# Halo tiles padded with cleared rows to 128, so that the transposes of probabilities and query rows read 128 rows

**Trace summary.** How to read it: one execution, slowest core, us unless ns; L and a number is a source line. 1 busy time by engine, 2 the same in 40 slices (tenths; PEclk the granted TensorE clock), 3 DMA queues, 4 the chain that set the end, 5 groups by cost and what they waited for, 6 DMA issues and landing times. The chain is left out here.

```text
span 1061.8 us, 14611 instructions; the slowest of 8 cores (1035.3 to 1061.8 us)
## 1 busy us (share of the span) xinstructions
PE 944.0 (89%) x5626; PEld 832.3 (78%) x5626; DVE 670.8 (63%) x967; ACT 540.4 (51%) x1169; POOL 319.2 (30%) x390
## 2 busy tenths in 40 slices
PE   3889967999896999999999999998699978887896
PEld 3889867887785988888888888875699866676675
DVE  5878959866582244444555545554478658989864
ACT  5454427564442454444455545542456457765743
POOL 1322304064943522222233233220012134524300
PEclk9989988999898888888999999996699999999989
DMA  8422037664451100000000001100787687778775
GB/s 256 127 80 71 10 99 198 175 190 137 140 159 40 37 24 21 20 21 21 21 21 21 21 21 33 29 20 0 212 245 241 196 260 251 238 247 272 240 239 194
DMA packets 72213, 128.70 MB, mean 121 GB/s; under 512 B 7760, under 2 KB 20496, under 8 KB 71376
## 3 DMA queue, kind: packets, MB, share of 16 engines
q1 hardware_dynamic: 72144, 127.77, 40.0%
HBM read 126.70 MB, written 1.05 MB: 120 GB/s over the span
## 5 line engine op out<-in xcount | busy, mean ns | idle before, releaser
L130 DVE TENSOR_TENSOR sl_second_w_lo<-ring,sl_second_w_hi 128x1024 fp32r<-128x1024 f32 x136 | 176.6, 1311 | 71.0 <-ACT sl_second_w_hi L123 68.8
L123 ACT ACTIVATE sl_second_w_hi<-ring 128x1024 fp32r<-128x1024 f32 x136 | 142.0, 1056 | 97.8 <-DMA ring<-in_a_w_o 33.4
L142 PE MATMUL la_kv<-la_kv_w_hi,c_hi 128*128 128x256 f32 x512 | 154.6, 302 | 7.0 <-DVE la_kv_w_lo L130 7.0
L144 PE MATMUL la_kv<-la_kv_w_hi,c_lo 128*128 128x256 f32 x512 | 149.5, 292 | 0.0
L143 PE MATMUL la_kv<-la_kv_w_lo,c_hi 128*128 128x256 f32 x512 | 149.5, 292 | 0.0
L152 PE MATMUL q_banks<-q_x_both,q_query_w_hi 128*128 128x384 f32 x320 | 103.4, 389 | 9.3 <-DVE q_x_both L822 6.8
L142 PEld LDWEIGHTS la_kv<-la_kv_w_hi,c_hi 128*128 128x128 f32 x512 | 103.8, 203 | 8.2 <-DVE la_kv_w_lo L130 7.2
L144 PEld LDWEIGHTS la_kv<-la_kv_w_hi,c_lo 128*128 128x128 f32 x512 | 104.0, 203 | 0.0
L143 PEld LDWEIGHTS la_kv<-la_kv_w_lo,c_hi 128*128 128x128 f32 x512 | 104.0, 203 | 0.0
L1023 POOL TENSOR_SCALAR la_r_k<-la_r_k 128x2 f32<-128x2 f32 x64 | 28.2, 440 | 249.7 <-ACT la_k_squares L1149 249.7
L142 PE MATMUL kl_banks<-kl_latent_w_hi,kl_x_hi 128*128 128x288 f32 x256 | 81.9, 320 | 17.3 <-DVE kl_latent_w_lo L130 16.6
(11 more groups left out here) (255 smaller groups left out, 2496.9 us busy)
## 6 DMA issues: line engine op xcount, KB each, us to landing
ring<-in_b_w_in SPq DMA_DIRECT2D x64, 512.0 KB, 5.7
ring<-in_a_w_in SPq DMA_DIRECT2D x40, 512.0 KB, 5.2
ring<-in_a_w_o SPq DMA_DIRECT2D x32, 512.0 KB, 5.5
ring<-in_b_w_o SPq DMA_DIRECT2D x32, 512.0 KB, 5.8
ring<-in_a_w_ukv SPq DMA_DIRECT2D x16, 512.0 KB, 4.3
x_place<-in_x_tiles SPq DMA_DIRECT2D x6, 1024.0 KB, 5.5
ring<-in_a_w_uq SPq DMA_DIRECT2D x16, 384.0 KB, 3.9
kl_raw<-in_a_w_in SPq DMA_DIRECT2D x8, 576.0 KB, 11.3
```

The lines of the kernel that those rows point to most:

```text
L123: self.nc.scalar.activation(hi, raw, ACT.Copy).then_inc(self.hi_made, 1)
L130: self.nc.vector.tensor_tensor(lo, raw, hi.bitcast(F32), ALU.subtract).then_inc(self.lo_made, 1)
L142: nc.tensor.matmul(to, a_hi, b_hi, start=clear, stop=False, skip_group_check=True)
L144: return nc.tensor.matmul(to, a_lo, b_hi, start=False, stop=last, skip_group_check=True)
```

**Starting point.**

| | us |
|---|---|
| median of 3 runs | 1066.81 |
| lowest and highest run | 1059.24, 1087.09 |
| profiled execution: span of its slowest core, 6 | 1061.8 |
| profiled execution: span of its fastest core, 5 | 1035.3 |
| PE busy in the span | 944.0 (89%), 5626 matmuls |
| PEld busy | 832.3 (78%) |
| DVE busy | 670.8 (63%) |
| ACT busy | 540.4 (51%) |
| POOL busy | 319.2 (30%) |

**Reference program.**

```python
def mla_layer(x, norm_g, w_in, q_norm_g, w_uq, kv_norm_g, w_ukv,
              qn_g, qr_g, kn_g, kr_g, w_o, cos, sin):
    ...
    q = (rmsnorm(c_q, q_norm_g) @ w_uq).reshape(B, S, MLA_HEADS, MLA_NOPE + MLA_ROPE)
    kv = (rmsnorm(c_kv, kv_norm_g) @ w_ukv).reshape(B, S, MLA_HEADS, MLA_NOPE + MLA_V)
    q_n = rmsnorm(q[..., :MLA_NOPE], qn_g)
    q_r = rope(rmsnorm(q[..., MLA_NOPE:], qr_g), cos, sin)
    ...
    o = chunk_causal_attention(q_cat, k_cat, v, (MLA_NOPE + MLA_ROPE) ** -0.5)
    o = o.reshape(B, S, MLA_WIDTH) * jax.nn.silu(gate)
    return x + o @ w_o
```

**Patch.** Three things, and what they need. First, the unused partitions 64 to 127 of the halo's buffers are cleared once by POOL at the start of a stage: tile 1 of `q_rows` in `Queries`, and the two buffers `probs[1][m]` in `LatentAttention`. The operations that fill these buffers write rows 0 to 63 only, so the rest stays zero. Second, the transposes read all 128 partitions of either tile and write 128 columns. The halo's result is 64 columns wide with 64 columns of zeros behind it; it is written first, and the own tile's result then overwrites the zeros. Third, ACT's first two exponentials of the halo wait for the clearing, and ACT, DVE and one place of PE in `Queries` wait for one more constant (`MADE` 5 in place of 4).

```diff
-            CONSTS, MADE = 5, 4
+            CONSTS, MADE = 5, 5
...
+                nc.gpsimd.memset(q_rows[:, :, 1, :], 0.0).then_inc(consts_made, 1)
...
-                            for t, rows in tiles:
-                                first = y * (BANK // 2) + (CHUNK if t == 0 else 0)
-                                last = nc.tensor.transpose(banks[0:b - a, turn_bank(i) + rope, first:first + rows],
-                                                           q_rows[0:rows, i % TRIPLE, t, y * QW + a:y * QW + b],
-                                                           ident[0:rows, 0:rows])
+                            for t, first in ((1, 0), (0, CHUNK)):
+                                at = y * (BANK // 2) + first
+                                last = nc.tensor.transpose(banks[0:b - a, turn_bank(i) + rope, at:at + P],
+                                                           q_rows[:, i % TRIPLE, t, y * QW + a:y * QW + b], ident[:, :])
...
+                for m in range(2):
+                    nc.gpsimd.memset(probs[1][m][:, :], 0.0).then_inc(rest_cleared, 1)
...
-                        for q, (first, end) in enumerate(rows_of):
-                            at = y * (BANK // 2)
-                            last = nc.tensor.transpose(to[:, at + first:at + end], probs[q][a % 2][0:end - first, keys],
-                                                       ident[0:end - first, 0:end - first])
+                        for q, first in ((1, 0), (0, CHUNK)):
+                            at = y * (BANK // 2) + first
+                            last = nc.tensor.transpose(to[:, at:at + P], probs[q][a % 2][:, keys], ident[:, :])
...
+                    if q == 1 and a < 2:
+                        act.wait_ge(rest_cleared, a + 1)
```

More of the change, by code:

```diff
@@ L968, in build @@
             out = ctx.enter_context(nc.psum_tensor("la_out", [P, BANK], F32))
-            gain_loaded, power_made = sem("gain_loaded"), sem("power_made")
+            gain_loaded, power_made, rest_cleared = sem("gain_loaded"), sem("power_made"), sem("rest_cleared")
             kv_full, v_hi_made, k_copied, v_split = sem("kv_full"), sem("v_hi_made"), sem("k_copied"), sem("v_split")
```

**Effect.** New time over old: 0.9642, so faster.

| | before | after |
|---|---|---|
| median, us | 1063.96 of 4 runs | 1021.73 of 4 runs |
| lowest and highest, us | 1059.24, 1087.09 | 1020.47, 1026.57 |
| ratio, 95% interval | | 0.9642, 0.9601 to 0.9682 |
| slowest core of the profiled execution, us | 1061.8 | 1018.7 |
| PE busy in it, us | 944.0 | 897.6 |

A forecast was written before the change was run, and what follows sets the result against it. PE was taken to bound the attention stage. Terms of 27.5 (heads 0 to 13), 2.3 (heads 14 and 15) and 2.6 us (queries) sum to 32.4 us: span 1029.4 us, median 1034 us, range 1018 to 1056 us.

The forecast's parts named there:

- What bounds the kernel, and the stall: Attention stage: PE sets the pace; four transposes of alternating height take 0.87 us a group, four equal ones 0.35 us.
- Heads 0 to 13: Attention stage: 56 groups of probability transposes each 0.52 to 0.53 us shorter; 27.5 us less after waits and clock.
- The wait of group 1 for ACT and DVE: Attention, group 0 to group 1: PE may wait 0 to 0.1 us once a head; 0.5 us in all.
- The term of 1.3 us for more work in the low stretch: Attention at 0.81 clock for 159 us: more of the heads' work falls into it, 1.3 us given back.
- Heads 14 and 15: Tail of the attention: shorter groups less waits on ACT and DVE, 2.3 us less; bounds 0 and 4.2.
- The query rows: Query stage: a turn 0.88 us shorter, hidden by waits for POOL except at each triple's last turn; 2.6 us less.
- The clearing: POOL's zeroing at stage starts: costs nothing in attention; in `Queries` taken at 0, at most 1.0 us.
- ACT and DVE as the bound: Rival, attention: each of 56 groups waits 0.3 us, so 16.8 us of the gain go: 1051 us; chance 0.06.
- The low clock through the attention: Rival: clock of 0.81 lasts through the whole attention, costing about 26 us: 1060 us; chance 0.06.
- into the last layer: Rival: the 0.81 clock reaches on into the last stage, up to 41 us longer: 1101 us; chance 0.02.
- Stall not removed: Rival, probability transposes: a group stays at 0.87 us or more: 1067 us, or 1073 us; chance 0.05.
- No overlap of equal loads: Rival, probability transposes: loads of equal tiles wait for transposes in flight, a group 1.68 us: 1112 us; chance 0.01.

The follow-up runs named there:

- grouped: Kernel before with each group of probability transposes reordered to own, own, halo, halo, nothing padded: 1034.54 us, ratio 0.9817 to the kernel before.
- doubled: Kernel after with every transpose of the probabilities made twice into the same columns: 1033.89 us, ratio 0.9819 to the kernel before.
- q_only: Kernel before with only the query rows padded as in the change, the probabilities left as they were: 1046.89 us, ratio 0.9944 to the kernel before.

**Why the prediction held, and where it didn't.**

*What bounds the kernel, and the stall.* Held. PE sets the pace before and after, and its cost in a group was the changes of height; `grouped` and `doubled` show it from two sides. A group was forecast at 0.35 us and takes 0.355.

*Heads 0 to 13.* Forecast 29.3 - 0.5 - 1.3 = 27.5 us. Measured at full clock 14 x 2.06 = 28.8 us, against 14 x 2.08 - 0.5, so 28.6, by the forecast's own terms at that clock. The wait of group 1 for ACT and DVE is there and is small. The timeline of the kernel after, core 3, PE, ACT and DVE, is the chain of the earlier trace rows:

```profile
462.69 0.60 PE L1091 MATMUL la_turned<-ident,la_probs 128*128 128x128 f32 x4
...
463.17 0.38 ACT L1144 ACTIVATE la_v_hi<-la_kv 128x256 fp32r<-128x256 f32 x1
...
463.43 0.50 ACT L1176 ACTIVATE la_pt<-la_turned 128x384 fp32r<-128x384 f32 x1
...
463.96 0.56 DVE L1234 TENSOR_TENSOR la_pt<-la_turned,la_pt 128x384 fp32r<-128x384 f32 x1
...
464.58 0.42 PEld L1091 LDWEIGHTS la_turned<-ident,la_probs 128*128 128x128 f32 x4
464.58 0.66 PE L1091 MATMUL la_turned<-ident,la_probs 128*128 128x128 f32 x4
```

DVE ends at 464.52 and the loads and the transposes start together at 464.58, so the first load no longer runs ahead: 464.58 - 462.69 = 1.89 us where 1.86 was forecast without a wait. That is some 0.02 to 0.06 us a head; 0.05 was taken. ACT's start is later than its place in the queue by little, as forecast: it ends the values' copy first. The term of 1.3 us for more work in the low stretch didn't occur, because the profile of after has no such stretch.

*Heads 14 and 15.* Forecast 2.3 us (0 to 4.2); measured 20.0 - 15.9 = 4.1 us. This term was mis-sized. The saving of a group was right (0.49 us at half clock, 0.5 taken), but I took 0.5 us for head 14 as a whole, where all eight groups gave it. The waits were mis-sized too, 1.3 us against 0.2, and it is luck that the clock, of which the forecast said nothing here, gave about 1.6 us back: the last groups ran at 2.4 GHz, not 1.2 GHz. That PE's closer work is what brought the full clock sooner was not tested by a run of its own.

*The query rows.* The price of a turn was right (0.85 us), and so was the rule that what a turn saves comes back as a wait for POOL, for the two triples of three: with the last turn of the last triple, three places gave 0.87 to 0.97 us each. In the last triple, of two pairs, the rule failed for the first turn. PE doesn't wait for POOL between the two turns there, and the interval gave 1.5 us that had been put at nothing. So 4.2 us came where 2.6 was forecast. The four rope transposes with 64 result partitions were a guess from the keys' row. A turn of eight is 0.849 us against 0.79 us for eight equal ones in `doubled`, so the narrower result costs 0.06 us in all, and the nearer bound was the right one.

*The clearing.* In the attention stage nothing of it is to be seen, as forecast: the longest idle time of ACT before an exponential is put down to DVE's maxima, none to POOL. In `Queries` it was taken at 0, with 1.0 us as the bound; it costs 0.85 us at the first turn, nearly the bound (0.8 us at DVE's split, on every core). This is the step that failed: I named ACT and DVE waiting for `MADE`, but not that POOL's squares, pushed back, slow what DVE does beside them. The net of the stage is 178.5 - 175.0 = 3.5 us.

*The sum.* 28.8 + 4.1 + 3.5 = 36.4 us by the stages, against 32.4 forecast and 38.1 (33.8 to 42.5) by the times. The remaining 1.7 us are within the interval. The forecast took the last layer as untouched. It takes 312.5 to 313.7 us in the four profiles with a longer attention stage (before, `q_only`, `grouped`, `doubled`) and 311 to 323 us in the seven with the short one, so some of the gain may be given back there. The times give no sign of it, and no run tested it.

*The absolute time.* 1034 was forecast, 1021.73 came, 12.3 us lower and still within 1018 to 1056. The base is the larger part: the forecast started from a median of 1066.81 us over three runs, one of which took 1087.09, while 1021.73 / 0.9642 puts the kernel before at 1059.7 us, 7.1 lower. The gain makes the other 5.6 us (1059.7 - 1021.7 = 38.0, less 32.4). A spread of that size in three runs should have been treated as a term, the way the wait of 0.5 us was. That the measured time lies within the range owes something to the 10 us that its lower end had for a shorter stretch at 0.81; the profile of the kernel after has none in the attention worth naming.

*The rivals.* ACT and DVE as the bound (0.3 us a group): 0.06 us at the most, once a head. Stall not removed: excluded by the group at 0.355 us. No overlap of equal loads: excluded by the row with four loads in 0.46 us, and by `doubled`. The low clock through the attention, or into the last layer: the low stretches moved, some of them into the last layer, and the total did not grow. Whether the granted clock depends on this change stays open; the profiles show other stretches after than before, in single executions. The ratios of 0.9613, 0.9642 and 0.9651 for the same kernel in three comparisons give no sign that it decides anything. Whether only the height of the tile matters, or its width too, was separated only as far as the rope turns go: they change the width from 128 to 64 and back, and the two changes cost at most the 0.06 us above. A padded input with 64 moved columns wasn't tried.

**What to carry to other kernels.**

Read what a matmul costs from start to start, and look at the loads: one that waits only for issue behind a tile of another height shows a change that cost 0.09 to 0.17 us here. Where small tiles alternate with full ones, put equal heights next to each other first (half of the gain here for a reordered loop), and pad where the zeros are free (the other half). Something put on POOL ahead of its reading work can move that work onto other operations of DVE, as it did here: price the shift, not only the added instruction.

**What the runs showed of the hardware that was not expected.**

Two transposes of 64 rows overlap each other as two of 128 rows do (0.11 us from start to start): what isn't overlapped is the load of the other height. Eight equal transposes (0.79 us) are cheaper than four that alternate (0.87 us), though four of the eight work on nothing new. And in the query stage moving POOL's squares away from one kind of DVE operation took a slow-down of 1.2 us off each of four and put 1.3 us on each of three larger splits later, so that the first turn came no sooner.
